# A two-block transformer on one core: splits of weight chunks reordered at the seams between products, and six smaller moves

## The edit

Chunks split ahead: in three products (`third` with `third_ahead`) GpSimd splits the third chunk first, as soon as all chunks but the last two of the product before are done; the third pair of halves lies elsewhere, and the first pair of tiles waits for three splits. The first product of the program and the first output product get the third pair too, without that order. The masks of the dilated attention are rounded by ScalarE during the query product. The output product `w_o` is led: 14 steps of its first two tiles are put between the last steps of the attention. The time step's vector work is spread over sixteen tiles in place of five. Two rotations of heads go ahead of the second half of the context's chain, and the low half of the attention output's second weight chunk waits until the rotations are done. The first normalization's factors, sums and scaled tiles lie in PSUM in place of SBUF, and one step fewer is waited for.

The diff, cut: lines around the changed ones are left out, and in `OutGemm` the matmuls that now read `w_h` and `w_l`.

```diff
-        third = (arena("third_hi", [P, 8, P], 56 * K, f32r), arena("third_lo", [P, 8, P], 60 * K, f32r))
+        third = (arena("third_hi", [P, 8, P], 132 * K, f32r), arena("third_lo", [P, 8, P], 136 * K, f32r))
         class Side:
...
             def __init__(self, w, tiles, parts, kt, rhs, t=TL, ctx_rhs=None, ctx_from=0, evac_act=None, evac_dve=None,
...
-                         early=None, free_k=None, third=None, first_after=0):
+                         early=None, free_k=None, third=None, first_after=0, third_ahead=True):
...
+                self.third_ahead = third is not None and third_ahead
...
                 def turn(i, a):
...
-                        sp.wait_ge(split_done, self.chunk0 + RAW * i + j + 1)
+                        late = self.third_ahead and isinstance(i, int) and i == 1 and j < SPL
+                        sp.wait_ge(split_done, self.chunk0 + RAW * i + j + (2 if late else 1))
...
-                self.loops(sp, turn)
+                self.loops(sp, turn, (1, 2) if self.third_ahead and not self.peel else None)
             def pool(self, pool):
                 def turn(i, a):
-                    for j in range(RAW):
+                    first = self.third is not None and isinstance(i, int) and i == 0
+                    for at_, j in enumerate((SPL, *range(SPL), *range(SPL + 1, RAW)) if first and self.third_ahead else range(RAW)):
...
-                        own = self.third is not None and isinstance(i, int) and n == SPL
+                        own = first and n == SPL
...
-                            pool.wait_ge(chunk_done, self.chunk0 + SPL)
+                            pool.wait_ge(chunk_done, self.chunk0)
...
-                        pool.wait_ge(hi_done, self.chunk0 + n + 1)
+                        pool.wait_ge(hi_done, self.chunk0 + RAW * i + at_ + 1)
...
                 def first_pair():
-                    pe.wait_ge(split_done, RAW + self.chunk0 + SPL)
+                    pe.wait_ge(split_done, RAW + self.chunk0 + SPL + (1 if self.third_ahead else 0))
...
             def __init__(self, w, parts, kt, rhs, tail, gate=None, k_gate=None, bank_gate=None, banks=(4, 5, 7, 0), t=TL,
-                         ctx_rhs=None, ctx_banks=(), side=None, hi_act=False, bank_gate_at=3, led=0, after=None):
+                         ctx_rhs=None, ctx_banks=(), side=None, hi_act=False, bank_gate_at=3, led=0, after=None, third=None, third_free=None):
...
+                self.third, self.third_free = third, third_free
...
             def pool(self, pool):
...
-                    raw, hi, lo = w_raw[n % RAW][:, 0:self.kt], s_hi[n % self.spl][:, 0:self.kt], s_lo[n % self.spl][:, 0:self.kt]
+                    raw, (hi, lo) = w_raw[n % RAW][:, 0:self.kt], self.split(c)
...
-                    pool.wait_ge(chunk_done, n - 1 if self.hi_act else n + 1)
+                    if self.third and c == SPL:
+                        pool.wait_ge(*self.third_free)
+                    else:
+                        pool.wait_ge(chunk_done, n - 1 if self.hi_act else n + 1)
...
+            def split(self, c):
+                s = (self.chunk0 + c) % self.spl
+                hi, lo = self.third if self.third and c == SPL else (s_hi[s], s_lo[s])
+                return hi[:, 0:self.kt], lo[:, 0:self.kt]
             def pe(self, pe):
...
+                    w_h, w_l = self.split(c)
...
         class Apply(Phase):
-            def __init__(self, src, nt, t, gain, shift, hi, lo, rms, gate=None, by=None):
+            def __init__(self, src, nt, t, gain, shift, hi, lo, rms, gate=None, by=None, bufs=None):
...
-                self.by = rstd if by is None else by
+                self.by, self.bufs = rstd if by is None else by, bufs or wk
...
-                        sig(nc.vector, nc.vector.scalar_tensor_tensor(wk[k % 2][:, 0:self.t], self.src(k), self.gain(k), self.by[:, 0:self.t],
+                        sig(nc.vector, nc.vector.scalar_tensor_tensor(self.bufs[k % 2][:, 0:self.t], self.src(k), self.gain(k), self.by[:, 0:self.t],
...
-                        src, hi = wk[q % 2][:, 0:self.t], self.hi(q).bitcast(f32)
+                        src, hi = self.bufs[q % 2][:, 0:self.t], self.hi(q).bitcast(f32)
...
-                    sig(nc.scalar, nc.scalar.activation(self.hi(k), wk[k % 2][:, 0:self.t], ACT.Identity, bias=bias), self.hi_ready)
+                    sig(nc.scalar, nc.scalar.activation(self.hi(k), self.bufs[k % 2][:, 0:self.t], ACT.Identity, bias=bias), self.hi_ready)
         class Residual(Phase):
...
+            def dve_rest(self, dve):
+                w = [wk[k % 2][:, 0:TC] for k in range(2)]
...
-        rstd_s = arena("rstd_s", [P, TC], 128 * K)
         class Start(Phase):
...
-                astep(nc.scalar.activation(rstd[:], ps[6][:], ACT.Ln, bias=epsv[:, 0:1]))
-                sig(nc.scalar, nc.scalar.activation(rstd[:], rstd[:], ACT.Exp, scale=-0.5), self.rstd)
+                astep(nc.scalar.activation(ps[6][:], ps[6][:], ACT.Ln, bias=epsv[:, 0:1]))
+                sig(nc.scalar, nc.scalar.activation(ps[6][:], ps[6][:], ACT.Exp, scale=-0.5), self.rstd)
...
-                astep(nc.scalar.activation(rstd_s[:], ps[7][:, 0:TC], ACT.Ln, bias=epsv[:, 0:1]))
-                sig(nc.scalar, nc.scalar.activation(rstd_s[:], rstd_s[:], ACT.Exp, scale=-0.5), self.rstd_c)
+                astep(nc.scalar.activation(ps[7][:, 0:TC], ps[7][:, 0:TC], ACT.Ln, bias=epsv[:, 0:1]))
+                sig(nc.scalar, nc.scalar.activation(ps[7][:, 0:TC], ps[7][:, 0:TC], ACT.Exp, scale=-0.5), self.rstd_c)
...
+                sums = ps[5][:, 0:32].rearrange("p (v n) -> p v n", v=2)
...
-                    vstep(nc.vector.tensor_tensor(mods[0][:, v, 0:16], ps[4][:, 0:32].rearrange("p (n v) -> p v n", v=2)[:, v], V("ada_b", 0, 16), ALU.add))
+                    last = nc.vector.tensor_tensor(sums[:, v], ps[4][:, 0:32].rearrange("p (n v) -> p v n", v=2)[:, v], V("ada_b", 0, 16), ALU.add)
+                vstep(last)
...
-                    last = nc.vector.scalar_tensor_tensor(gains[0][:, v, 0], mods[0][:, v, 8:16], 1.0, V("norm_g", 0, 8), ALU.add, ALU.mult)
+                    nc.vector.scalar_tensor_tensor(gains[0][:, v, 0], sums[:, v, 8:16], 1.0, V("norm_g", 0, 8), ALU.add, ALU.mult)
+                    last = nc.vector.tensor_copy(mods[0][:, v, 0:16], sums[:, v])
...
             def sp(self, sp, i, j):
-                if isinstance(i, int) and (i, j) == (1, 0):
+                if isinstance(i, int) and (i, j) == (0, 0):
...
             def dve_first(self, dve):
...
+                self.rope.heads(dve, 0, 2)
+                self.chain.dve_rest(dve)
             def act(self, act, i, n):
...
             def __init__(self, side):
...
+                side.rope = self
...
             def dve(self, dve):
+                self.heads(dve, 2, len(self.side.heads))
...
+            def heads(self, dve, first, end):
...
-                for j, (x_, t, gain) in enumerate(self.side.heads):
+                for j, (x_, t, gain) in list(enumerate(self.side.heads))[first:end]:
...
-                self.done = upto(self.copied, n)
+                self.done, self.attention = upto(self.copied, n), None
             def group(self, i, n):
...
+                if (i, n) == (5, 0):
+                    self.attention.round_masks(act)
...
+                    if u >= 16:
+                        self.out.lead(pe, (3, 1, 2)[u - 16])
...
+                self.out.lead(pe, 8)
             def dve(self, dve):
                 def maximum(u):
...
-            def act(self, act):
+            def round_masks(self, act):
...
+            def act(self, act):
...
-        d_dt = arena("d_dt", [NSH, TL], 112 * K)
-        d_cs = arena("d_cs", [NSH, TL], 114 * K)
-        d_ec = arena("d_ec", [NSH, TL], 116 * K)
-        d_t = [arena(f"d_t{i}", [NSH, TL], (118 + 2 * i) * K) for i in range(3)]
+        d_dt = arena("d_dt", [NSH, TL], 32 * K)
+        d_cs = arena("d_cs", [NSH, TL], 34 * K)
+        d_ec = arena("d_ec", [NSH, TL], 36 * K)
+        d_t = [arena(f"d_t{i}", [NSH, TL], (38 + 2 * i) * K) for i in range(3)]
...
-                if (i, n) == (4, 1):
+                if (i, n) == (6, 1):
...
-                if (i, n) == (3, 0):
+                if (i, n) == (5, 0):
...
-                if (i, n) == (4, 3):
+                if (i, n) == (6, 3):
...
-                if (i, n) == (1, 2):
+                t = 4 * i + n
+                if t == 6:
...
+                if t == 7:
...
-                    for c in (13, 11, 9):
-                        vstep(nc.vector.tensor_tensor(e[:], e[:], u[:], ALU.mult))
-                        vstep(nc.vector.tensor_scalar(e[:], e[:], 2.0 / c, None, ALU.add))
-                if (i, n) == (2, 0):
-                    for c in (7, 5, 3, 1):
-                        vstep(nc.vector.tensor_tensor(e[:], e[:], u[:], ALU.mult))
-                        vstep(nc.vector.tensor_scalar(e[:], e[:], 2.0 / c, None, ALU.add))
-                if (i, n) == (2, 2):
```

(44 more changed lines are left out.)

## The computation

```python
def reference(x, c, ctx, c_ctx, ...):
    x = first_block(x, c, ctx, c_ctx, ...)
    return second_block(x, ...)

def first_block(x, c, ctx, c_ctx, ...):                 # x (1,512,1024), ctx (1,256,1024)
    for l in range(2):
        m_lat = (silu(c) @ ada_w[l] + ada_b[l])[:, None]; m_ctx = silu(c_ctx) @ ada_w[l] + ada_b[l]
        sh1, sc1, g1, sh2, sc2, g2 = split(m_lat, 6); csh1, csc1, cg1, csh2, csc2, cg2 = split(m_ctx, 6)
        h_lat = rmsnorm(x, norm_g[l, 0]) * (1 + sc1) + sh1
        h_ctx = rmsnorm(ctx_s, norm_g[l, 0]) * (1 + csc1) + csh1
        y_lat, y_ctx = pool_hgrn_mixer(...) if l % 2 == 0 else gqa_mixer(...)   # gqa: projections, grid_rope on q and k, attention
        x = x + g1 * rmsnorm(y_lat, norm_g[l, 1])
        f = swiglu(rmsnorm(x, norm_g[l, 2]) * (1 + sc2) + sh2, ffn_w_in[l], ffn_w_out[l])
        x = x + g2 * rmsnorm(f, norm_g[l, 3])           # the context likewise, in layer 0
    return x

def second_block(x, ...):
    x = x + mamba2_mixer(rms_norm(x), w_in, conv, dt_bias, a_log, ...)          # dt = softplus(dt_raw + dt_bias), cumulated per chunk
    x = x + conv_ffn(rms_norm(x), ...)
    k_sh, v_sh = shared_kv(x, ...)
    q = partial_rotary(rms_norm(x) @ w_q)
    for g, (window, dilation) in enumerate(((128, 1), (512, 4), (2048, 16))):
        out[g], lse[g] = dilated_group_attention(q[:, :, g], k_sh[:, :, g], v_sh[:, :, g], window, dilation)   # banded masks
    o = einsum('gbsh,gbshd->bshd', softmax(lse, axis=0), out)
    x = x + o @ w_o
    x = x + conv_ffn(rms_norm(x), ...)
    return rms_norm(x) * final_norm
```

## Baseline

| | before |
|---|---|
| median of 3 runs | 3312.74 us |
| the profiled execution's own time | 3310.67 us |
| its span | 3308.8 us |
| TensorE busy (PE) | 3192.6 us, 96% |
| VectorE busy (DVE) | 1578.6 us, 48% |
| GpSimd busy (POOL) | 1665.5 us, 50% |
| ScalarE busy (ACT) | 914.2 us, 28% |
| share of the chain that ended last: PE / DVE / ACT / POOL | 85% / 8% / 2% / 2% |

### Its profile

How to read it: one execution, slowest core, us unless ns; L and a number is a source line. 1 busy time by engine, 2 the same in 40 slices (tenths; PEclk the granted TensorE clock), 3 DMA queues, 4 the chain that set the end, 5 groups by cost and what they waited for, 6 DMA issues and landing times.

```text
span 3308.8 us, 41527 instructions
## 1 busy us (share of the span) xinstructions
PE 3192.6 (96%) x15832; PEld 2608.0 (79%) x15832; DVE 1578.6 (48%) x2380; ACT 914.2 (28%) x1662; POOL 1665.5 (50%) x880
## 2 busy tenths in 40 slices
PE   7999989999999899999989999999999998999998
PEld 3889868888999756788867877788888787888886
DVE  5887658722332863211037666525531365645521
ACT  3122331111353353111023245422211313722210
POOL 1540036665887404566645633366666563066664
PEclk9999999999999999999999999999999999999999
DMA  5540026632454101233312311133332222023332
GB/s 214 191 143 14 7 77 225 237 121 92 147 180 152 58 1 58 71 95 104 103 62 77 95 46 45 51 96 95 95 110 89 90 89 72 1 91 98 96 103 70
DMA packets 84552, 319.30 MB, mean 96 GB/s; under 512 B 9200, under 2 KB 10864, under 8 KB 83376
## 3 DMA queue, kind: packets, MB, share of 16 engines
q1 hardware_dynamic: 84400, 317.20, 29.2%
HBM read 315.06 MB, written 2.10 MB: 96 GB/s over the span
## 4 chain that ended last, share of the span: by engine, by line
PE 85%; DVE 8%; ACT 2%; issue 2%; POOL 2%; DMA 1%; SPq 0%; DVEq 0%; POOLq 0%; ACTq 0%
PE two L334 15%; PE two L336 15%; PE two L335 15%; PE two L469 7%; PE two L471 7%; PE two L470 7%; PE two L2125 1%; PE two L2105 1%; PE two L2701 1%; PE two L1513 1%; PE two L2703 1%; PE two L2702 1%; PE two L2687 1%; PE two L1516 1%; PE two L2248 1%
## 5 line engine op out<-in xcount | busy, mean ns | idle before, releaser
L334 PE MATMUL two<-h_hi,w_hi 128*128 128x512 f32 x2152 | 853.9, 397 | 12.1 <-DVE c_acc L2421 6.5
L336 PE MATMUL two<-h_hi,w_lo 128*128 128x512 f32 x2152 | 846.2, 393 | 0.0
L335 PE MATMUL two<-h_lo,w_hi 128*128 128x512 f32 x2056 | 805.6, 392 | 0.0
L283 POOL TENSOR_TENSOR w_lo<-w_raw,w_hi 128x1024 fp32r<-128x1024 f32 x299 | 736.1, 2463 | 33.4 <-ACT w_hi L358 10.2
L281 POOL TENSOR_SCALAR w_hi<-w_raw 128x1024 fp32r<-128x1024 f32 x279 | 295.9, 1060 | 777.0 <-issue 402.5
L334 PEld LDWEIGHTS two<-h_hi,w_hi 128*128 128x128 f32 x2152 | 405.9, 189 | 105.2 <-DVE c_acc L2421 7.7
L336 PEld LDWEIGHTS two<-h_hi,w_lo 128*128 128x128 f32 x2152 | 405.6, 188 | 89.8
L443 POOL TENSOR_SCALAR w_hi<-w_raw 128x1408 fp32r<-128x1408 f32 (+1 forms) x106 | 135.3, 1277 | 653.0 <-PE two L471 439.1
L335 PEld LDWEIGHTS two<-h_lo,w_hi 128*128 128x128 f32 x2056 | 387.6, 189 | 86.1 <-issue 1.4
L447 POOL TENSOR_TENSOR w_lo<-w_raw,w_hi 128x1408 fp32r<-128x1408 f32 (+1 forms) x112 | 337.6, 3015 | 24.4 <-DVE zx L2956 9.2
L469 PE MATMUL two<-hid_hi,w_hi 128*128 128x512 f32 x704 | 276.2, 392 | 0.0
(11 more groups left out here) (519 smaller groups left out, 5553.9 us busy)
## 6 DMA issues: line engine op xcount, KB each, us to landing
w_raw<-w_f0u SPq DMA_DIRECT2D x88, 512.0 KB, 3.6
row_raw<-ada SPq DMA_DIRECT2D x48, 512.0 KB, 5.3
w_raw<-w_ssm SPq DMA_DIRECT2D x48, 512.0 KB, 3.5
w_raw<-w_f0d SPq DMA_DIRECT2D x32, 704.0 KB, 4.0
w_raw<-w_f1u SPq DMA_DIRECT2D x44, 512.0 KB, 3.5
w_raw<-w_f2u SPq DMA_DIRECT2D x44, 512.0 KB, 3.5
w_raw<-w_f3u SPq DMA_DIRECT2D x44, 512.0 KB, 3.5
ada_raw<-ada SPq DMA_DIRECT2D x32, 512.0 KB, 3.7
```

The source lines that it names most:

```text
L283: nc.gpsimd.tensor_tensor(lo[:, 0:self.kt], w_raw[j][:, 0:self.kt], hi[:, 0:self.kt].bitcast(f32), ALU.subtract).then_inc(split_done, 1)
L334: nc.tensor.matmul(dst, w_h[:, k], hi, start=kk == 0, stop=False)
L335: nc.tensor.matmul(dst, w_h[:, k], lo, start=False, stop=False)
L336: last = nc.tensor.matmul(dst, w_l[:, k], hi, start=False, stop=kk == self.parts * self.kt - 1)
```

## A guess before measuring

The prediction took the matrix engine to bound the kernel, busy 96% of 3308.8 us. Removed waits summed to 34 us, about 3279 us; with 5 us taken off for following waits it gave 3284 us, range 3273 to 3296.

## On the chip

The kernel now needs 1.5% less time.

The kernel after takes 3263.15 us (3261.95 to 3263.23) against 3312.84 us; the ratio is 0.9851 with a 95% interval of [0.9837, 0.9865]: 49.7 us less. I had given 3284 us and 3273 to 3296, so the direction holds and the size does not.

The account below looks back on a forecast made before the run.

Parts of the forecast that it names:

- time step: Convolution's evictions, delayed 6.5 us by the time step's vector chain: spread over more tiles, it should win 6 us.
- rotations: Attention's start, waiting 5.9 us for the rotations: two of them move into vector idle time, to win 5.5 us.
- masks: Masks' rounding, a 7.3 us wait, moves into the product before: about 6 us should go, as the last tile's eviction remains.
- the third split buffer in the first output product: Wait for GpSimd's halves in the first output product: a third buffer should remove 2.6 of 3.3 us.
- the buffer: Wait for GpSimd's halves in the first product: a third split buffer should remove 3.4 of 4.0 us.
- the factors in PSUM: Start of the kernel: putting the first factors in PSUM should win about 2 us, by the same blocking.
- the seams: Three seams: splitting the third chunk before the product ends should give 1.5 to 2 us each, 5 us in all.
- the led output product: End of the dilated attention: the led output projection fills gaps (4.1 us, and the last head's values), to win 3.3 us.
- the matmuls were taken as fixed: Whole kernel: the change takes away no matmul of any size, so only the matrix engine's waits can be won.
- The 5 us taken off for waits that follow: Vector chains behind masks and rotations: previously hidden waits would follow some removed ones, so 5 us were deducted.
- The prediction's way to the other side: Seams: a third chunk landing or splitting late holds every seam, other gains are returned: about 3322 us; slower 0.02.

## Looking back

### Why the direction was right and the size too small

**The main cause: TensorE no longer stands still.** In ten stretches, cut at the same matmuls in both traces, TensorE's idle time fell from 80.6 to 43.3 us, by 37.2 us of the 49.0 us that these stretches lost. The prediction added up the waits that the change touches and came to 34 us. Most of its terms held: time step 6 predicted and 6.5 us of idle time measured, rotations 5.5 and 5.8, masks 6 and 7.0, the third split buffer in the first output product 2.6 and 2.6, and at the start 5.4 (3.4 for the buffer, 2 for the factors in PSUM) and 5.4. With the masks moved alone, the kernel took 3301.5 us against 3311.57 us and the stretch lost 8.1 us, idle and matmul time together; with the time step put back alone, the kernel went from 3263.15 to 3273.4 us. The start, the rotations and the first output product's buffer, 13.8 of the 37.2 us, are read from the two traces; no run put them back alone. That the sum came so near is partly luck: the seams gave 4.7 us more and the led output product 3.0 us less than predicted, and these errors nearly cancel.

**The step that failed first: the matmuls were taken as fixed.** The prediction said that the change takes away no matmul of any size, and left it there. The same matmuls became 11.8 us shorter in these stretches (11.7 us over the whole span, 3192.6 to 3180.9 us, for 15832 matmuls in both traces). With the waits alone the kernel would have taken about 3276 us, inside the range that was given; this takes it out of it. Before, the granted clock (1.00 is 2.4 GHz) was 0.88 to 0.97 in nine of the stretches: part of each ran at 1.2 GHz. After, it is 1.00 in four of them. That the pauses bring this on was shown at three of them without moving any work: with unused matmuls run in the first output product's 2.6 us wait, the wait ended when it did, the clock stayed at 1.00 in place of 0.96, and the stretch took 45.14 us in place of 46.83 us (46.7 and 46.8 us at 0.96 in two other kernels with that wait); the same in the waits for the rotations and the masks gave 1.1 and 2.2 us. Contention with the moved work can't explain these 5.0 us, as it was still in place. For the rest of the 11.8 us, such as 3.1 us at the start and 2.3 us at the time step, the cause is read from the clock and not shown; 1.5 us of it fell to a stretch that the change did not touch (last section), and at the output product `w_o` the matmuls became 1.6 us longer. The Trainium skill ("TensorE: Matmul & The Clock Gate", section "Terms") puts the penalty at the time at the lower clock times the missing share; by the clocks of the ten stretches that would be an estimate of 20 us saved (38 less 18). The rows show 11.8 us and decide. One reason is that TensorE waits for part of the time at the lower clock: the dilated attention's start took 45.75 us with 41.98 us of matmuls at 0.96, and in another kernel 45.75 us with 40.58 us at 1.00.

**The 5 us taken off for waits that follow.** The prediction expected vector chains behind the masks and the rotations to take back 5 us. In the terms of these two a little was already off for that (6 of the 7.3 us, 5.5 of the 5.9 us). Behind the masks 2.4 us did appear, for the last tile's eviction, but two waits that had followed the masks, 2.0 and 1.0 us for the next tiles of VectorE and ScalarE, shrank to 0.3 and 0.5 us, and the idle time there still fell by 7.0 us (5.6 us in kernels where the clock there was 1.00, at the same length). The further 5 us were not needed. One loss appeared elsewhere, 0.9 us in the scan ahead of the first output product, where the moved split now runs.

**The seams were mis-sized: 5 us predicted, 9.7 us of idle time measured.** The first vector pair of a seam took 4.32 us beside GpSimd's split, and the prediction compared it with 2.3 us at another seam. But that pair ran beside a split as well, and the addition after it was held too. In the kernel before, VectorE and then GpSimd at the second seam:

```profile
1307.63 2.34 DVE L692 SCALAR_TENSOR_TENSOR wk<-y,gains,rstd 128x512 f32<-128x512 f32 x2 [7.03 <-ACT rstd L667]
1309.89 2.82 DVE L695 TENSOR_TENSOR x<-x,wk 128x512 f32<-128x512 f32 x1
...
1307.95 1.49 POOL L281 TENSOR_SCALAR third_hi<-w_raw 128x1024 fp32r<-128x1024 f32 x1
1309.52 2.65 POOL L283 TENSOR_TENSOR third_lo<-w_raw,third_hi 128x1024 fp32r<-128x1024 f32 x1
```

With the third chunk split ahead the pair takes 1.41 us at the first seam, and at the second the pair and the addition take 1.82 and 0.68 us, so a seam wins about 3 us, not 2. With the third chunk put back in its turn the pair took 4.32 us again, the three seams were 9.6 us longer, and the kernel took 3271.52 us. The Trainium skill ("SBUF — State Buffer", section "SBUF: two separate sides") says that a VectorE instruction with two SBUF inputs and a GpSimd instruction that reads SBUF take a shared port as an exclusive lock, and the loser blocks fully. This trace agrees: 4.32 us beside the split, 1.41 us without. The prediction's way to the other side, a third chunk that is split late and holds every seam (3322 us, a time that it did not work out from rows), did not appear: the three seams became 3.8, 2.7 and 3.5 us shorter.

**The led output product was over-sized: 3.3 us predicted, 0.3 us measured.** The first steps of the output product `w_o`, put between the last steps of the attention, do fill the gaps of the attention's last steps (TensorE's waits for `d_far`, a tile of the attention from ScalarE, fell from 4.1 to 0.7 us). But TensorE then arrives early at what follows. In the kernel after it waits there:

```profile
2839.23 0.51 PE L509 MATMUL two<-o_hi,w_hi 128*128 128x512 f32 x1 [1.44 <-DVE o_lo L2340]
...
2849.41 0.50 PE L482 MATMUL two<-o_hi,w_hi 128*128 128x512 f32 x1 [3.01 <-POOL w_lo L454]
```

It waits 1.44 us for a head's value, and 3.01 us for the third weight chunk: its split goes into the pair of halves of the first chunk, which is done only when the led tile ends, late. Without the led steps, at the same granted clock (0.98), the stretch is 0.3 us longer (88.53 against 88.23 us), and the kernel took 3263.61 us. The wait had moved, not gone.

Put together: the 33.8 us of waits (34 in the prediction) became 37.2 us (seams 4.7 more, led product 3.0 less, masks, time step and rotations 1.8 more), 11.8 us of matmul time were not counted, and the 5 us taken off were not needed.

### What to carry to other kernels

When a bound engine waits, price the wait and then look at the granted clock behind it: filling three pauses here with unused matmuls won 1.1 to 2.2 us each, although the waits ended when they did. When the price of an overlap is read from another place in the trace, check that the other place is free of the same overlap. Filling an engine's gaps with work from the next stage wins only if that stage's next input is ready sooner too.

### What the runs showed of the hardware that was not expected

The same pause doesn't always bring the clock down. In the state-space output product, which the change did not touch, TensorE was idle for 2.84 us before and 2.85 us after; before, the clock was 0.96 and the stretch took 44.07 us, after it was 1.00 and 42.60 us. It went by the kernel as far as one trace of each shows: the three kernels built on the one before took 44.0 to 44.6 us at 0.96, the three built on the one after 42.6 us at 1.00. At `w_o` the clock was 0.98 or 1.00 from kernel to kernel, 88.2 to 88.6 us or 86.6 to 87.0 us. What decides it was not found, so about 1.5 us at each such place depend on more than the wait itself. And a lower clock can cost nothing: the dilated attention's start took 45.75 us at 0.96 (idle 3.77 us) and, with the third chunk at the seams split in its turn again, 45.75 us at 1.00 (idle 5.17 us), as other engines set the pace there.
